# Gated products made one tile earlier, next layer's modulation groups beside up tiles, and layers written out, in a two-layer trunk kernel

**Trace summary.** The page is one execution under the profiler, slowest core; times in us unless marked ns, Lnnn a source line. Parts: engine busy times, 40 slices in busy tenths (PEclk is TensorE's granted clock), DMA queues, the critical chain, the costliest instruction groups (busy, mean ns, idle before and its releaser), DMA issues.

```text
span 1985.9 us, 30350 instructions
## 1 busy us (share of the span) xinstructions
PE 1800.6 (91%) x10658; PEld 1613.5 (81%) x10658; DVE 1056.9 (53%) x1689; ACT 881.4 (44%) x1532; POOL 38.0 (2%) x62
## 2 busy tenths in 40 slices
PE   3997998999999899999989889988999997999996
PEld 2974897779998688888878578966899887888885
DVE  1658745654243365555556668476433335555555
ACT  3535635653342443333454266376434326333333
POOL 1000100000000000000000000000000000000000
PEclk9999999999999899999989999999999998999998
DMA  7430333223264263333333213322233722333332
GB/s 306 139 117 1 130 127 124 69 72 127 96 244 170 95 265 117 116 118 117 119 121 107 74 65 109 127 85 85 92 123 139 278 96 77 117 116 116 116 117 85
DMA packets 56898, 244.14 MB, mean 123 GB/s; under 512 B 6432, under 2 KB 6512, under 8 KB 53072
## 3 DMA queue, kind: packets, MB, share of 16 engines
q1 hardware_dynamic: 49824, 181.43, 27.3%
q0 software_dynamic: 6960, 61.21, 8.0%
HBM read 238.64 MB, written 3.96 MB: 122 GB/s over the span
## 4 chain that ended last, share of the span: by engine, by line
PE 65%; DVE 14%; issue 9%; ACT 8%; DMA 2%; DVEq 1%; ACTq 1%; POOL 0%; POOLq 0%
PE ps L1392 18%; PE ps L1394 17%; PE ps L1393 17%; DVE conv L2032 2%; DVE conv L2027 2%; ACT w_hi L1673 2%; PE ps L1477 2%; DMA ckv<-in_ada 2%; DVE w_lo L1948 1%; DVE in_lo L1952 1%; PE ps L665 1%; PE ps L636 1%; ACT region L935 1%; PE ps L699 1%; ACT conv L1919 1%
## 5 line engine op out<-in xcount | busy, mean ns | idle before, releaser
L1673 ACT ACTIVATE w_hi<-raw 128x1024 fp32r<-128x1024 f32 x344 | 364.1, 1059 | 801.2 <-PE ps L1394 800.2
L1948 DVE TENSOR_TENSOR w_lo<-raw,w_hi 128x1024 fp32r<-128x1024 f32 x280 | 348.8, 1246 | 433.5 <-ACT w_hi L1673 389.9
L1392 PE MATMUL ps<-h_hi,w_hi 128*128 128x384 f32 x1632 | 558.8, 342 | 8.8 <-DVE h_lo L1952 6.1
L1394 PE MATMUL ps<-h_hi,w_lo 128*128 128x384 f32 x1632 | 551.2, 338 | 0.0
L1393 PE MATMUL ps<-h_lo,w_hi 128*128 128x384 f32 x1632 | 551.2, 338 | 0.0
L1392 PEld LDWEIGHTS ps<-h_hi,w_hi 128*128 128x128 f32 x1632 | 308.2, 189 | 20.9 <-DVE h_lo L1952 7.4
L1393 PEld LDWEIGHTS ps<-h_lo,w_hi 128*128 128x128 f32 x1632 | 308.4, 189 | 2.8 <-issue 0.5
L1394 PEld LDWEIGHTS ps<-h_hi,w_lo 128*128 128x128 f32 x1632 | 308.0, 189 | 0.0
L1392 PE MATMUL ps<-w_hi,in_hi 128*128 128x512 f32 (+1 forms) x424 | 165.3, 390 | 34.9 <-DVE in_lo L1952 29.1
L1392 PE MATMUL ps<-in_hi,w_hi 128*128 128x384 f32 (+1 forms) x512 | 179.8, 351 | 8.2 <-DVE w_lo L1948 3.6
L1394 PE MATMUL ps<-in_hi,w_lo 128*128 128x384 f32 (+1 forms) x512 | 176.2, 344 | 0.0
(11 more groups left out here) (257 smaller groups left out, 1899.2 us busy)
## 6 DMA issues: line engine op xcount, KB each, us to landing
raw<-in_weights SPq DMA_DIRECT2D x346, 512.0 KB, 3.3
region<-in_ada POOLq DMA_DIRECT2D x16, 2048.0 KB, 9.2
mix<-in_ada POOLq DMA_DIRECT2D x2, 1536.0 KB, 27.1
wide<-in_ada POOLq DMA_DIRECT2D x2, 1536.0 KB, 7.2
region<-in_ada POOLq DMA_DIRECT2D x2, 1536.0 KB, 7.2
region<-in_ada POOLq DMA_DIRECT2D x2, 1024.0 KB, 19.4
wide<-in_ada POOLq DMA_DIRECT2D x2, 1024.0 KB, 22.7
region<-in_state POOLq DMA_DIRECT2D x2, 1024.0 KB, 5.0
```

Source lines behind the costliest of these rows:

```text
L1392: pe.matmul(out, ah, bh, start=start, stop=False)
L1394: m = pe.matmul(out, al, bh, start=False, stop=stop)
L1673: act.activation(w_hi[:, j % AHEAD, :], raw[:, nxt, :], ACT.Copy).then_inc(hi_made.sem, 1)
L1948: dve.tensor_tensor(w_lo[:, j % AHEAD, :], raw[:, (j + AHEAD) % RING, :], w_hi[:, j % AHEAD, :].bitcast(F32), ALU.subtract).then_inc(lo_ma ...
```

**Starting point.**

| | before |
| --- | --- |
| median of 3 runs | 1983.19 us (1982.26 to 1985.37) |
| profiled execution | 1987.82 us, span 1985.9 us |
| PE busy | 1800.6 us (91%) |
| PE weight load busy | 1613.5 us (81%) |
| DVE busy | 1056.9 us (53%) |
| ACT busy | 881.4 us (44%) |
| mean granted TensorE clock | 0.978 of full speed |
| HBM traffic | 122 GB/s over the span |

**Reference program.**

```python
def conv_mlp(h, lw):
    u = dwconv_centred(h @ lw["w_up"], lw["conv_ffn_w"], lw["conv_ffn_b"])
    a, g = jnp.split(u, 2, axis=-1)
    return (jax.nn.silu(a) * g) @ lw["w_down"]

def trunk_layer(x, cvec, lw, ctx):
    sh1, sc1, g1, sh2, sc2, g2 = adaln_params(cvec, lw["w_ada"], lw["b_ada"])
    h = rms_norm(x, lw["g_pre_mix"]) * (1 + sc1) + sh1
    mix, ctx_out = token_mixing(h, lw, ctx)
    x = x + g1 * rms_norm(mix, lw["g_post_mix"])
    h = rms_norm(x, lw["g_pre_ffn"]) * (1 + sc2) + sh2
    x = x + g2 * rms_norm(conv_mlp(h, lw), lw["g_post_ffn"])
    return x, ctx_out
```

**Change tried.**

- Feed-forward stage: the high and low parts of the gated product i+1 are made within down tile i, ahead of that tile's refill and split, and no longer after the convolution of the next a tile.
- The loop over the layers is written out on TensorE, ScalarE and VectorE; the loop over turns inside the feed-forward stage is one turn shorter, and more of its triples are written out.
- Groups 0 to 3 of the second layer's modulation are computed in halves beside the up tiles 14, 15, 16 and 18 of the first layer, their columns at tiles 17 and 19, and kept in SBUF.
- At the passages ScalarE and VectorE go from chunk to chunk: the first diagonals are made before the last update and before the weight split. TensorE runs 18 bf16 matmuls there whose result nobody reads (stay_busy).
- vector(L, 4), the fifth modulation vector, is made at step 11 of the last merge in place of step 12.

```diff
+NEXT_SIDES = {14: 0, 15: 1, 16: 2, 18: 3}
+NEXT_COLUMNS = {17: (0, 1, 2), 19: (3,)}
 FFN_SIDES = {6: 4, 7: 5, 8: 8, 9: 9, 10: 11, 11: 12}
-DVE_LINKS = 54
...
-            if g == 3:
-                return gated[:, 0:2 * P]
-            at = g if g < 3 else g % 2
+            at = g % 3 if g < 4 else g % 2
             return dts[:, :, :].rearrange("p a b -> p (a b)")[:, at * 2 * P:(at + 1) * 2 * P]
+        cols_kept = dts[:, 8, 48:80]
...
-            return ps[:, 6 if v < 2 else 4, at:at + 16]
+            return ps[:, 4, at:at + 16]
+        next_cols = ps[:, 6, T:T + 32]
...
+        def stay_busy(pe, bank, n):
+            for _ in range(n):
+                pe.matmul(ps[:, bank, :], ident_bf[:, :], repeat(far_bf[:, 0, :], 4), start=True, stop=True)
...
-            turns = (FF_B - 2) // RING - 1
+            turns = (FF_B - 2) // RING - 2
...
+            def side_half(L, g, p):
+                if p == 0:
+                    queue = side_in[SIDE_QUEUE[g]]
+                    pe.wait_ge(queue.sem, queue.at(L, SIDE_ARRIVED[g]))
+                for kk in range(DB // 2):
+                    for i in range(SIDE_TILES):
+                        at = kk * 256 + p * P
+                        m = pe.matmul(ps[32 * i:32 * i + 32, 6 + p, T:T + P], cond_pad[:, i % 2 * (DB // 2) + kk, :],
+                                      side_tile(g, i)[:, at:at + P], start=(kk == 0), stop=(kk == DB // 2 - 1))
+                if p:
+                    m.then_inc(side_used.sem, 1)
...
+                out = mod_cols(v)[:, 8 * (g % 2):8 * (g % 2) + 8] if L == 0 or g > 3 else next_cols[:, 8 * g:8 * g + 8]
                 for p in range(2):
-                    m = pe.matmul(mod_cols(v)[:, 8 * (g % 2) + 4 * p:8 * (g % 2) + 4 * p + 4],
+                    m = pe.matmul(out[:, 4 * p:4 * p + 4],
                                   mod_rows(g)[:, p * P:(p + 1) * P], pick, start=True, stop=True)
...
-            with pe.Fori(0, LAYERS) as L:
+            for L in range(LAYERS):
                 pe.wait_ge(taken.sem, taken.at(L, AHEAD))
-                side(L, 0)
-                side(L, 1)
-                pe.wait_ge(rows_out.sem, rows_out.at(L, 1))
-                side(L, 2)
-                turn_context(L, 0)
-                pe.wait_ge(rows_out.sem, rows_out.at(L, 2))
-                side(L, 3)
-                pe.wait_ge(rows_out.sem, rows_out.at(L, 4))
-                for g in range(4):
-                    columns(L, g)
+                if L == 0:
+                    side(L, 0)
+                    side(L, 1)
+                    columns(L, 0)
+                    columns(L, 1)
+                    side(L, 2)
+                    turn_context(L, 0)
+                    columns(L, 2)
+                    side(L, 3)
+                    columns(L, 3)
+                    pe.wait_ge(cols_taken.sem, cols_taken.at(L, 2))
+                else:
+                    stay_busy(pe, 6, 10)
+                    turn_context(L, 0)
+                    stay_busy(pe, 6, 8)
                 turn_latent(L, 0)
...
+                pe.wait_ge(gain_taken.sem, gain_taken.at(L, 4))
+                stay_busy(pe, 6, 10)
                 turn_context(L, 1)
+                stay_busy(pe, 6, 8)
                 turn_latent(L, 1)
...
+                    if isinstance(i, int) and L + 1 < LAYERS:
+                        if i in NEXT_SIDES:
+                            side_half(L + 1, NEXT_SIDES[i], 0 if a else 1)
+                        for g in NEXT_COLUMNS.get(i, ()) if a else ():
+                            columns(L + 1, g)
...
+            def rows_half(L, g, p):
+                if g == 3 and p == 0:
+                    act.wait_ge(cols_made.sem, cols_made.at(L, 1))
+                m = act.activation(mod_rows(g)[:, p * P:(p + 1) * P], ps[:, 6 + p, T:T + P], ACT.Copy)
+                if p:
+                    m.then_inc(rows_out.sem, 1)
...
+            def passage(L, which, t):
+                for c in range(CHUNKS):
+                    post_square(L, which, c, t)
+                ends = which == 1 and L + 1 == LAYERS
+                if not ends:
+                    pre_square(L, which + 1, 0)
+                refill(L, t, t // RING, t % RING)
+                if not ends:
+                    pre_square(L, which + 1, 1)
+                    pre_square(L, which + 1, 2)
...
-            with act.Fori(0, LAYERS) as L:
-                pre_square(L, 0, 0)
-                rows(L, 0)
-                rows(L, 1)
-                pre_square(L, 0, 1)
-                rows(L, 2)
-                pre_square(L, 0, 2)
-                rows(L, 3)
+            for L in range(LAYERS):
+                if L == 0:
+                    for c in range(CHUNKS):
+                        pre_square(L, 0, c)
+                    for g in range(4):
+                        rows(L, g)
                 act.wait_ge(params_in.sem, params_in.at(L, 16))
                 modulate(L, 0)
...
-                post_squares(L, 0, t)
-                refill(L, t, t // RING, t % RING)
-                for c in range(CHUNKS):
-                    pre_square(L, 1, c)
+                passage(L, 0, t)
...
+                    if a and isinstance(i, int) and i == 1:
+                        product_hi(0, 0)
                     refill(L, t, turn, j)
+                    if isinstance(i, int) and L + 1 < LAYERS and i in NEXT_SIDES:
+                        rows_half(L + 1, NEXT_SIDES[i], 0 if a else 1)
...
-                    elif not first:
-                        product_hi(i - 1, 1 - slot)
-                def last():
-                    product_hi(FF_B - 1, (FF_B - 1) % 2)
-                    act.activation(stat[:, 20:21], eps, ACT.Sqrt)
-                ffn_stage(act, up, lambda t, turn, j, i, slot: refill(L, t, turn, j), last)
+                def down(t, turn, j, i, slot):
+                    product_hi(i + 1, 1 - slot)
+                    refill(L, t, turn, j)
+                    if isinstance(i, int) and i == FF_B - 2:
+                        act.activation(stat[:, 20:21], eps, ACT.Sqrt)
+                ffn_stage(act, up, down)
                 t = STAGES["ffn"][0] + 3 * FF_B - 1
-                post_squares(L, 1, t)
-                refill(L, t, t // RING, t % RING)
+                passage(L, 1, t)
...
+            def add_update(L, which, c):
+                dve.wait_ge(post_root.sem, post_root.at(L, CHUNKS * which + c + 1))
+                link(L, dve.reciprocal(stat[:, 8 + c:9 + c], stat[:, 3 + c:4 + c]))
+                update = flat[:, c * D:(c + 1) * D]
+                link(L, dve.scalar_tensor_tensor(out=update, in0=update, scalar=stat[:, 8 + c:9 + c],
+                                                 in1=gain[which][:, min(c, 1), :], op0=ALU.mult, op1=ALU.mult))
+                dve.tensor_tensor(x[:, c, :], x[:, c, :], update, ALU.add).then_inc(x_done.sem, 1)
+            def diagonal(L, which, c):
+                dve.wait_ge(pre_root.sem, pre_root.at(L, CHUNKS * which + c + 1))
+                link(L, dve.reciprocal(stat[:, 17 + c:18 + c], stat[:, 14 + c:15 + c]))
+                dve.tensor_scalar(diag[:, c, :], ident, stat[:, 17 + c:18 + c], None, ALU.mult)\
+                   .then_inc(diag_ready.sem, 1)
+            def passage(L, which, t):
+                ends = which == 1 and L + 1 == LAYERS
+                add_update(L, which, 0)
+                add_update(L, which, 1)
+                if not ends:
+                    diagonal(L, which + 1, 0)
+                add_update(L, which, 2)
+                if not ends:
+                    diagonal(L, which + 1, 1)
+                split(L, t, t // RING, t % RING)
+                if not ends:
+                    diagonal(L, which + 1, 2)
...
+            def keep_columns(L, groups):
+                lo, hi = 8 * groups[0], 8 * groups[-1] + 8
+                dve.wait_ge(cols_made.sem, cols_made.at(L, groups[-1] + 1))
+                dve.tensor_copy(cols_kept[:, lo:hi], next_cols[:, lo:hi]).then_inc(cols_back.sem, 1)
...
+                made = mod_cols(v) if L == 0 or v > 1 else cols_kept[:, 16 * v:16 * v + 16]
+                m = dve.tensor_tensor(out if kind == 0 else mod[:, :, :], made.rearrange("p (k s) -> p k s", s=2),
                                       spread(param("b_ada", v * DB, DB), 2), ALU.add)
...
-            with dve.Fori(0, LAYERS) as L:
-                pre(L, 0)
+            for L in range(LAYERS):
+                if L == 0:
+                    for c in range(CHUNKS):
+                        diagonal(L, 0, c)
                 dve.wait_ge(params_in.sem, params_in.at(L, 16))
                 dve.wait_ge(cols_made.sem, cols_made.at(L, 4))
+                if L:
+                    dve.wait_ge(cols_back.sem, cols_back.at(L - 1, 2))
                 settle(dve, dve_marks)
...
+                    if a and isinstance(i, int) and i == 1:
+                        product_lo(0, 0)
                     split(L, t, turn, j)
                     n = 0 if a else 1
```

(93 more changed lines are left out.)

**Predicted.** The prediction took TensorE, busy for 91% of the span, as the bound, with its stalls to be gained. Its terms, 36 + 8 + 13 - 9 = 48 us off, gave 1937 us, range 1924 to 1954.

**Outcome.** Faster: a run takes 2.7% less time than it did.

| | before | after |
| --- | --- | --- |
| median of 4 runs | 1982.72 us | 1929.03 us (1925.71 to 1933.27) |
| ratio | | 0.9732, 95% interval 0.9707 to 0.9757 |
| profiled execution, span | 1985.9 us | 1931.2 us |
| PE busy | 1800.6 us (91%) | 1802.9 us (93%) |
| mean granted TensorE clock | 0.978 | 0.982 |

What follows compares the result with a forecast made beforehand.

Steps and rivals of the forecast that it cites:

- the parts of the gated product, made one tile earlier: Feed-forward down tiles: making both parts a tile ahead ends TensorE's wait, 0.85 us a triple, 36 us off.
- The way in which it could have ended slower: Feed-forward refill delayed and layers written out: the gain is given back, ending near 1990 us; chance of slower 0.03.
- weights late behind the parts: Feed-forward refill behind the product's parts makes weights late, about 1 us a triple, giving the 36 us back.
- instruction waits of the written-out layers: Layers without their loop: the code adds instruction waits at each tile; no separate size given.
- The passages: From w_o to feed-forward: first diagonal no longer behind the third update and weight split, about 4 us off, twice.
- the bf16 matmuls might get in the way: Busy products on TensorE might get in the way, so a little less than the 48 us off; not priced.
- Between the layers: From the down tiles' end to steady products: 15 us instead of 27.5, plus 1 for the clock; 13 off.
- a clock that stays up: TensorE's clock staying up between the two layers saves 1 us more, counted within the 13 us there.
- The modulation groups beside the up tiles: Four groups in smaller pieces beside the up tiles cost at least 1.8 us each, and columns: 9 to 10 on.
- the two table loads: Between the layers: two table loads go, counted with modulation groups and columns in 15 us instead of 27.5.
- its main term: Feed-forward stage: the down tiles' wait for the gated product goes, 2 x 21 x 0.85 = 36 us off.

**Why the prediction was right, and where it was off.**

The forecast was 1937 us, 46 us off; measured were 1929.03 us, 53.7 us off, ratio 0.9732 (0.9707 to 0.9757).

**The main cause: the parts of the gated product, made one tile earlier.** The forecast said that every down tile waits for the low part of its product, that the true loss is 0.85 us a triple rather than the 0.54 us of idle time, and that 36 us would go. With this part of the change alone the kernel before took 1942.24 us in place of 1981.72: 39.5 us off. The mechanism was right, and by the traces so was the size: the two feed-forward stages fell by 36.9 us together, a triple from 13.44 us to 12.61 in layer 1 and from 13.45 to 12.45 in layer 2, which is 0.83 and 1.00 us each. The remaining 2.6 us of the 39.5 lie outside these stages or in the noise, which is 3 us to either side.

**The way in which it could have ended slower: weights late behind the parts, and instruction waits of the written-out layers.** The refill and split of a down tile do start later, but the split ends at 831.21 in one such tile and the first product that needs it starts at 831.75. The forecast had put 0.6 us between the two; the trace has 0.54. The weights stayed on time by half a microsecond. Writing out the layers, for which the forecast feared instruction waits at each tile, cost nothing: alone it took 10.5 us off.

**The passages: mis-sized.** The forecast read the step from the wait for the first diagonal and put the gain at 4 us a passage. The first diagonal did come early: from the start of the last w_o product to the context matmuls (those that turn the prompt's chunk to features, with the first diagonal) are 6.1 us after (676.00 to 682.10) and 9.9 us before (678.60 to 688.49), 3.8 us less, as forecast. But the inner passages gained only 1.8 and 2.6 us. In the kernel before, the feed-forward stage waited for TensorE's own matmuls behind the first diagonal; the last diagonal was there before the latent matmuls (those of the sample's two chunks) started:

```profile
688.94 0.29 DVE L1978 TENSOR_SCALAR gate<-consts,stat 128x128 f32<-128x128 f32 x1
692.07 4.55 PE L1525 MATMUL ps<-gate,x 128*128 128x128 f32 x32
```

In the kernel after, two things stand in the way of the lead. The eight bf16 matmuls between the context and the latent matmuls take 2.7 us of the chain that ended last: the last diagonal is written at 686.45 and the latent matmuls start at 688.46. And the third chunk's update of x, with the square for its norm, keeps its place (the last diagonal is written 10.45 us behind the start of the last w_o product, and 10.34 us in the kernel before): without the bf16 matmuls the chain goes through that square and ScalarE's modulation, and the first of the passages took 16.8 us, 2.9 less than in the kernel before and not 4; the other inner one took 16.8 us with and without them. With the old order put back in the changed kernel it took 1934.67 us, 5.6 us more for three passages, where the forecast's size makes 12. The step that was off is taking the lead of the first of three diagonals for the gain of the stage; that the bf16 matmuls might get in the way it had named, without a price.

**Between the layers: nearly right.** Forecast were 13 us off, with a clock that stays up among them; the traces show 10.6. With only the layers written out the stretch fell by 3.1 us. The changed kernel with its passages in the old order takes 19.3 us there, 5.4 less still, which is put down here to the removal of the groups and columns, though that was not run by itself, and the order gives the last 2.1. The clock stayed up only in part: the context matmuls at 987.60 ran 3.29 us, against 2.05 us where the same 16 records ran at the start of the kernel before. Over the 18 us around this stretch the granted clock was 0.91, and 0.74 without the matmuls put in for that purpose. Yet those matmuls gain nothing in time, since without them the kernel took 1927.38 us.

**The modulation groups beside the up tiles: right.** Forecast were 9 to 10 us on. One half group in the kernel after, beside an up tile, is

```profile
865.43 1.08 PE L1499 MATMUL ps<-region,cond_pad 128*32 128x128 f32 x32
```

and a triple with two halves takes 14.89 to 14.97 us in place of 12.61, the two with columns alone 13.85 and 12.96. Summed over the six triples this is 10.8 us on. Against the 5.4 us saved between the layers, moving the groups did not pay by the traces; this pair was not run by itself.

**Missed altogether: the modulation vector at step 11.** The forecast did not price the move of the fifth modulation vector by one step at all. It is the second largest gain. TensorE's column matmuls waited for this vector, 6.3 us in two times in the kernel before, and after the one looked at the granted clock stood at 0.50 for 6 us. Moved alone it took 12.1 us off (1971.28 against 1983.34), and put back in the changed kernel it cost 9.9. The list of waits had that row; its idle time alone is 0.3% of the kernel, and in the trace of the kernel before the half clock behind it doubled that. With the wait put back in the changed kernel one of its two stalls was not followed by half clock, so the doubling is not certain.

**Missed too: the layers written out.** Alone it took 10.5 us off (1971.2 against 1981.72), of which the forecast counted the two table loads. Some 7 us are spread over the layers and were not located.

So the forecast was near in part by luck: its main term was right, it had 6 us too much for the two inner passages and the stretch between the layers (by the traces 15 in place of 21), and left out two terms of 12 and about 7 us, which are more than the 7.7 us by which the whole missed. The single parts sum to more than the whole: 39.5 + 12.1 + 10.5 + 5.6 - 5.4 for the groups = 62.3 us against 53.7. Each of these differences has an interval of some 3 to 7 us to either side, so the gap may be noise or overlap; that stays open.

**What to carry to other kernels.**

When a tile waits for its operand, look at how much earlier the operand's input was ready, and move its last steps forward by a whole tile, after checking that what they push back (here the refill) has room; here 39.5 us came from moving two instructions a triple. A short stall of TensorE, three microseconds long, can cost up to twice its length (it cost 3.2 to 6.5 us here), so a row of waits with few but long entries deserves a price of its own. And for a chain of chunks, follow each chunk to the start of the next stage: a first diagonal 3.8 us earlier gave 1.8 us, for eight matmuls that nobody reads stood behind it, and with those out 2.9 us, for then the third chunk was last.

**What the hardware showed that was not expected.**

- Several constant paces at one granted clock: in the feed-forward stage of layer 1 in the kernel after every triple takes 12.61 us, after the triples with modulation groups 12.45, and in layer 2 12.67. The kernel with the parts moved alone has 12.61 in layer 1 and 12.45 in layer 2. The granted clock is 1.00 throughout:

```profile
780.00:856.00 76.00, 76.00 (x400) 71.49 (x399) 45.92 (x79) 30.77 (x42) 0.00 (x0) 1.00 0.36 124
1700.00:1830.00 130.00, 130.00 (x680) 122.00 (x679) 78.35 (x135) 51.96 (x72) 0.00 (x0) 1.00 0.37 125
```

  No run shows what sets the pace. It is worth up to 4.5 us a stage: layer 2's took 279.5 us here and 274.95 without the bf16 matmuls, but also 274.96 with them and the vector put back to step 12.
- Runs of one kernel spread with the mean granted clock: with the vector put back to step 12 they took 1932.92 us at 0.987 and 1945.12 us at 0.980, with 1936.64 at 0.985 and 1941.13 at 0.984 between.
- An activation table load is 1.28 us in these traces, and the next ScalarE instruction starts right behind it (1000.34 to 1001.64 in the kernel before). The Trainium skill, "ScalarE: Activation LUTs", section "What ACT_TABLE_LOAD costs", gives about 1283 ns for the load, with which the trace agrees, and about 1380 ns more of drain, of which the load at 1000.34 shows nothing: ScalarE ended the instruction before at 1000.33. Of the load at 997.88 this can't be said, since ScalarE was idle for 1.84 us before it for a reason that the trace does not name.
